# First layer of an eight-core backbone kernel: the norm's shift enters as biases, and loads and sums ahead of it are re-ordered

## The chip, the cores and the metric

The kernel runs on the 8 cores of one Trainium2 chip. Each core computes one sample of the batch, all with the same program and the same weights, so the cores don't talk to each other but read from shared memory at the same time. The time is device microseconds of the slowest core, the median of 3 runs. Engines are TensorE (PE, with PEld its weight loads), VectorE (DVE), ScalarE (ACT), GpSimd (POOL) and SyncE (SP).

## What is computed

Four layers on 2048 latent tokens and 256 context tokens of width 1024. Only the head of layer 0 matters here:

```python
for l in range(DEPTH):
    mod = silu_c @ w_mod[l] + b_mod[l]
    sh1, sc1, g1, sh2, sc2, g2 = [m[:, None, :] for m in jnp.split(mod, 6, axis=-1)]
    ...
    hx = modulate(rms_norm(x, norm1_g[l]), sh1, sc1)      # z * (1 + scale) + shift
    if l % 2 == 0:
        hc = modulate(rms_norm(xc, norm1_g[l]), sh1c, sc1c)
        out_x, out_c = even_mixer(hx, hc, ...)
    ...

def even_mixer(hx, hc, w_in, ...):
    px = hx @ w_in                       # u (pooling) | q | k | v
    ...
    q = axial_rope(q, ang_r, ang_c)
    k = axial_rope(k, ang_r, ang_c)
    y_pool = multiscale_pool(u, pool_w, pool_scale)
    y_attn = window_attention(q, k, v, kc, vc, sink)
```

`multiscale_pool` subtracts each token from a mean of its neighbours, so a constant added to u cancels there.

## The kernel before

Activations lie transposed: X (residual, f32) and H (bf16, input of the matmuls) are [128, 8, tokens], eight chunks of 128 channels. Tokens come in five tiles: the context tile CTX (number 4, 256 tokens, columns 2048 and on) and tiles 0 to 3 of 512 tokens. A block is 128 tokens; blocks 16 and 17 are the context's.

The work of each engine is a list of **units**, named by kind, layer and place: `st` sums the squares of a norm over TensorE's ones, `mod` is one slab of 512 columns of `w_mod` (slabs 0 and 1 of a layer are the shift of norm 1, slabs 2 and 3 its scale), `K`, `V`, `Q`, `U` are the input projection (one bank of PSUM each: 8 matmuls of 512 tokens, V 32 matmuls of 128), `rp` is the rotation's permutation matmul, `sc` and `pv` the scores and values of one block and one key block, `bd` the pooling band of a block, `fold` and `O` the output projection, `s1` and `s2` the MLP. On the other engines, `sq` squares X on ScalarE, `ad` adds squares on GpSimd (six adds a tile), `nm` is one chunk of the norm (VectorE multiplies X by scale and by the root RST into TMP, ScalarE adds the shift and writes H), `ab` makes the scale's table AB, `dn`, `rc` and `fi` finish a block's softmax, `mk` masks, `head` makes the pooling weights PWT from PWF.

A planner (`Plan`, with the table `US` of costs and `needs()` for what each unit waits for) is run when the program is built and fixes each engine's order and the PSUM banks. Each engine then runs its list strictly in order: a unit that waits holds up all behind it on that engine. Waits are on counting semaphores, one for each kind.

Weights come as slabs of 8 x 128 x 512, f32 in memory and cast to bf16 by GpSimd's DMA queue into ten slots of 512 KB (WH, in pairs WR); `slot_of` places a slab, and its load waits for the last unit on what it displaces (`load_behind`), and for the mod slabs 4 to 11 of layer 0 also on a unit Q (`HOLD`). Loads of GpSimd's queue land in order. X, the rotation's tables roc and ros, and PWF are loaded by SyncE's queue; `X_BEHIND` says behind which unit of TensorE the later tiles of X are issued.

In layer 0 the order of GpSimd's queue is: constants (PRM the permutation, MSK, BDG, BOF the bands), mod slabs 0, 1, 2, 3, the kv slab (half a slab: K and V), then q behind `mod` 0, then u behind `mod` 1. The norm of layer 0 can't begin before slab 3, since `ab` needs the scale and the shift. Squares of CTX and tile 0 are summed whole by ones (8 matmuls, `by_ones`); those of tile 1 and later first go through the six adds on GpSimd and then take 2 matmuls. V's eviction is ScalarE's.

## Time and profile before

| | us |
|---|---|
| median of 3 runs | 3074.94 |
| lowest, highest | 3072.22, 3078.33 |
| profiled execution | 3071.71 |
| its span, slowest core (core 3) | 3070.1 |
| its spans, all cores | 3048.2 to 3070.1 |
| TensorE busy in the span | 2926.4 |

The page lists for each engine its busy time, and the trace each instruction with its start, duration, and the idle time of its engine before it with what ended that. TensorE is busy 95% of the span, so what counts is where it is not. "PEclk" in a stretch is the granted clock, 1.00 for 2.4 GHz and 0.50 for 1.2 GHz. L850 is the helper through which all matmuls go, L853 that of ScalarE, L856, L859 and L865 those of VectorE, L1732 the slab loads of GpSimd, L1757 its adds, L1777 SyncE's loads of X.

### The profile page before, as it was taken

Reading aid. Unit: us, or ns where it says so; the run is one execution under the profiler, and the core shown is the slowest. Engines: PE = TensorE matmul, PEld = TensorE weight load, DVE = VectorE, ACT = ScalarE, POOL = GpSimd, SP = SyncE. Lnnn points to the kernel's source line nnn. Section 1 sums busy time; section 2 is a strip of 40 time slices with the busy share of each in tenths; the row PEclk is TensorE's granted clock in tenths of the full one; section 3 lists DMA queues with packets and bytes.
Section 4 is the critical chain, followed back from the end, with each engine's and each line's share of the span. In section 5 each row is a group of like instructions: output and inputs, shape, how many; then the busy total and the mean of one; then the engine's idle time right before and its main releaser. Section 6 shows DMA issues by size and latency. Waiting matters only on the chain.

```text
span 3070.1 us, 43568 instructions; the slowest of 8 cores (3048.2 to 3070.1 us)
## 1 busy us (share of the span) xinstructions
PE 2926.4 (95%) x17932; PEld 1373.6 (45%) x17932; DVE 2022.0 (66%) x2992; ACT 1194.9 (39%) x1904; POOL 443.7 (14%) x394
## 2 busy tenths in 40 slices
PE   3999999999989999999999999999999989999996
PEld 2434545545544444555554434444444434444442
DVE  1866855666765588656669668656666568866657
ACT  3767411111565564111137565111127446411113
POOL 1313200000320112000013022000013011200003
PEclk8999999999999999999999999999999999999998
DMA  9690365312244744753312112673323484142112
GB/s 177 123 136 1 56 99 94 56 28 37 48 75 121 143 96 72 110 83 56 48 28 35 28 28 42 88 114 60 49 35 63 115 151 84 14 68 42 28 28 110
DMA packets 210918, 220.22 MB, mean 72 GB/s; under 512 B 13088, under 2 KB 183584, under 8 KB 210720
## 3 DMA queue, kind: packets, MB, share of 16 engines
q0 software_dynamic: 143136, 147.97, 32.8%
q1 hardware_dynamic: 67584, 69.47, 8.6%
q8 instruction: 141, 2.31, 0.3%
...
## 4 chain that ended last, share of the span: by engine, by line
PE 78%; DVE 9%; DMA 5%; ACT 3%; POOL 2%; issue 1%; SPq 1%; POOLq 0%; DVEq 0%; ACTq 0%
PE ps L850 78%; DVE TMP L859 3%; DVE X L859 2%; DMA gscratch<-gst 2%; DVE yb L856 2%; DMA wr<-w_mod 1%; POOL HF L1757 1%; DMA g<-gscratch 1%; DVE outb L859 1%; SPq L1816 1%; DVE hid L856 1%; POOL H L1757 1%; DMA wr<-w 1%; ACT HF L853 1%; ACT H L853 1%
## 5 line engine op out<-in xcount | busy, mean ns | idle before, releaser
L850 PE MATMUL ps<-H,wr 128*128 128x512 bf16 (+1 forms) x6624 | 1400.2, 368 | 10.9 <-DMA wr<-w 4.1
L859 DVE SCALAR_TENSOR_TENSOR X<-ps,MODV,X 128x512 f32<-128x512 f32 (+1 forms) x1296 | 903.5, 717 | 162.3 <-PE ps L850 98.2
L850 PE MATMUL ps<-hid,wr 128*128 128x512 bf16 (+1 forms) x4608 | 981.7, 369 | 16.6 <-DVE hid L856 14.8
L850 PEld LDWEIGHTS ps<-H,wr 128*128 128x128 bf16 x6624 | 640.4, 98 | 722.5 <-issue 28.1
L853 ACT ACTIVATE RB<-ps 128x512 f32<-128x512 f32 (+1 forms) x648 | 369.6, 572 | 1339.8 <-PE ps L850 1300.4
L856 DVE TENSOR_TENSOR hid<-RB 128x512 bf16<-128x512 f32 (+1 forms) x576 | 406.2, 709 | 535.6 <-ACT RB L853 535.0
L850 PEld LDWEIGHTS ps<-hid,wr 128*128 128x128 bf16 x4608 | 449.1, 98 | 512.3 <-DVE hid L856 16.7
L1757 POOL TENSOR_TENSOR HF<-HF 128x512 f32<-128x512 f32 (+1 forms) x152 | 206.0, 1355 | 520.7 <-ACT HF L853 506.2
L859 DVE SCALAR_TENSOR_TENSOR TMP<-X,AB,RST 128x512 f32<-128x512 f32 (+1 forms) x296 | 228.3, 805 | 24.7 <-ACT H L853 12.4
L853 ACT ACTIVATE H<-TMP,AB 128x512 bf16<-128x512 f32 (+1 forms) x296 | 196.2, 688 | 93.6 <-DVE TMP L859 93.2
L853 ACT ACTIVATE HF<-X 128x512 f32<-128x512 f32 (+1 forms) x304 | 175.4, 602 | 114.6 <-DVE X L859 55.9
L853 ACT ACTIVATE P<-ps 128x1024 bf16<-128x1024 f32 x160 | 157.7, 1023 | 95.3 <-PE ps L850 94.6
L1732 POOL DMA_DIRECT2D wr<-w x64 | 52.5, 820 | 971.2 <-PE ps L850 971.2
L850 PE MATMUL ps<-H,wh 128*128 128x512 bf16 (+1 forms) x656 | 144.1, 371 | 11.7 <-ACT H L853 6.9
L850 PE MATMUL ps<-g,w 128*32 128x512 bf16 (+1 forms) x2304 | 133.7, 377 | 18.2 <-DMA g<-gscratch 13.7
L856 DVE TENSOR_TENSOR w<-ID,DWT 128x1024 bf16<-128x1024 bf16 x72 | 91.8, 1278 | 78.6 <-PE ps L850 78.5
L1732 POOL DMA_DIRECT2D wr<-w_mod x48 | 42.4, 886 | 507.4 <-PE ps L850 507.3
L1757 POOL TENSOR_TENSOR H<-HF 128x512 bf16<-128x512 f32 (+1 forms) x76 | 101.7, 1339 | 33.5 <-ACT HF L853 22.4
L850 PEld LDWEIGHTS ps<-H,wh 128*128 128x128 bf16 x656 | 63.4, 99 | 85.5 <-ACT H L853 6.8
L850 PEld LDWEIGHTS ps<-g,w 128*32 128x32 bf16 x2304 | 56.9, 98 | 89.6 <-issue 30.2
L859 DVE SCALAR_TENSOR_TENSOR gst<-RB,ps 128x512 bf16<-128x512 f32 (+1 forms) x72 | 46.7, 654 | 65.4 <-PE ps L850 46.9
L853 ACT ACTIVATE yb<-ps,VEC 128x512 f32<-128x512 f32 (+1 forms) x72 | 46.8, 657 | 102.1 <-PE ps L850 102.1
...
## 6 DMA issues: line engine op xcount, KB each, us to landing
wr<-w POOLq DMA_DIRECT2D x64, 1024.0 KB, 11.0
wr<-w_mod POOLq DMA_DIRECT2D x48, 1024.0 KB, 9.3
g<-gscratch SPq DMA_DIRECT2D x256, 135.0 KB, 3.2
...
X<-xT SPq DMA_DIRECT2D x4, 2048.0 KB, 12.0
wr<-pw POOLq DMA_DIRECT2D x8, 1024.0 KB, 8.5
...
```

The costliest lines, as they stand in the source:

```text
L850: return self.carry(self.engine.matmul(*args, **kw))
L853: return self.carry(self.engine.activation(*args, **kw))
L856: return self.carry(self.engine.tensor_tensor(*args, **kw))
L859: return self.carry(self.engine.scalar_tensor_tensor(*args, **kw))
L1732: e.dma_start(slab_ap(slab), slab_src(slab)).then_inc(slab_in[slot_of(slab)[0]], 16)
L1757: e.tensor_tensor(out, piece(a, ti), piece(c, ti), ALU.add).then_inc(pool_ad, 1)
L1816: e.dma_start(G4[m % 3][32 * j:32 * j + 32, :, 0:n + 28], src).then_inc(g_in[m % 3], 16)
```

## The change

1. The first norm of layer 0 leaves the shift out: ScalarE copies TMP to H. The shift enters behind the projection. A VectorE unit `sh` makes SHIFT (bf16) from mod slabs 0 and 1; a TensorE unit `bi` multiplies it by the kv slab (`bi` 0) and by the q slab (`bi` 1); VectorE copies the products to BKV and BQ and adds them in the evictions of K, Q and V of layer 0. U needs none. V's eviction moves from ScalarE to VectorE, in layer 2 too.
2. GpSimd's queue in layer 0 becomes: mod 2, mod 3, kv, u, mod 0, mod 1, constants, q. The constants, and on SyncE's queue PWF and the first roc and ros, wait for `mod` 3 (the scale's second slab).
3. Tile 1's squares are summed by ones, and X's tile 1 is issued behind `bi` 0 instead of the first Q of CTX.
4. The bands of CTX and tile 0 (`bd`) wait on TensorE for the last Q of their tile, since U now comes long before Q, and `bd` writes H.
5. With new units, costs and streams, the planner lays out every engine anew, up to the second half of layer 2.

```diff
 def by_ones(l, nrm, ti):
-    return (l, nrm, ti) in ((0, 0, CTX), (0, 0, 0), (DEPTH, 0, 3))
+    return (l, nrm, ti) in ((0, 0, CTX), (0, 0, 0), (0, 0, 1), (DEPTH, 0, 3))
...
-            return pair(0, slab[2] + 1 if slab[2] < 4 else 3 + slab[2] % 2), 2
+            return pair(0, {0: 4, 1: 3, 2: 3, 3: 1}.get(slab[2], 3 + slab[2] % 2)), 2
...
+MOD_FIRST = [2, 3, 0, 1] + list(range(4, 12))
...
-            s["proj"] += kv + q + u if ti in (CTX, 0) else kv + u + q
+            if (l, ti) == (0, CTX):
+                early = (kv, u, q)
+            elif (l, ti) == (0, 0):
+                s["proj"] += [early[0][0], kv[0]] + early[1] + u + [early[0][1], kv[1]] + early[2] + q
+            else:
+                s["proj"] += kv + q + u if ti in (CTX, 0) else kv + u + q
...
+            if l == 0 and tile_of_block(u[2]) in (CTX, 0):
+                out.append(("PE", ("Q", l, tile_of_block(u[2]), 3)))
...
+CONSTS_BEHIND = ("mod", 0, 3)
+TABLES_BEHIND = ("mod", 0, 3)
-X_BEHIND = {1: ("Q", 0, CTX, 0), 2: ("Q", 0, 0, 0), 3: ("Q", 0, 0, 3)}
+X_BEHIND = {1: ("bi", 0, 0), 2: ("Q", 0, 0, 0), 3: ("Q", 0, 0, 3)}
...
+                elif k == "bi":
+                    if ahead("DVE", ("sh", 0)):
+                        e.wait_ge(dve["sh"], 1)
...
+                    if u[2] == 0:
+                        for c in range(8):
+                            e.matmul(ps[0][:, 0:2], w[:, c, 0:128], SHIFT[:, c, :], start=c == 0, stop=c == 7)
+                        for s in range(2):
+                            for c in range(8):
+                                mm = e.matmul(ps[0][:, 128 + 128 * s:256 + 128 * s], SHIFT[:, c, s:s + 1].broadcast_to([128, 128]), w[:, c, 128:256],
+                                              start=c == 0, stop=c == 7)
+                    else:
+                        for j in range(4):
+                            for c in range(8):
+                                mm = e.matmul(ps[0][:, 2 * j:2 * j + 2], w[:, c, 128 * j:128 * j + 128], SHIFT[:, c, :], start=c == 0, stop=c == 7)
+                    mm.then_inc(pe["bi"], 1)
...
+                        if (l, nrm) == (0, 0):
+                            a = e.activation(H[:, c, t0:t0 + n], tb, AF.Copy)
...
+                elif k == "sh":
...
+                    e.tensor_copy(SHIFT[:, :, :], MODV2[0][:, 0:16].rearrange("p (j s) -> p j s", s=2)).then_inc(dve["sh"], 1)
...
+                    if l == 0:
+                        vb = BKV[:, 128 + 128 * s:256 + 128 * s].unsqueeze(1).broadcast_to([128, n // 128, 128])
+                        e.tensor_tensor(V[:, t0 // 128:(t0 + n) // 128, :], pb, vb, ALU.add).then_inc(dve["V"], 1)
+                    else:
+                        e.tensor_copy(V[:, t0 // 128:(t0 + n) // 128, :], pb).then_inc(dve["V"], 1)
...
+                        e.scalar_tensor_tensor(RB[r][:, :], pb, bias, ROC[:, :], ALU.add, ALU.mult)
...
+                        e.scalar_tensor_tensor(UB[n % 2][:, :], pb, bias, ROS[:, :], ALU.add, ALU.mult).then_inc(dve[k], 1)
...
+                    elif ahead("PE", CONSTS_BEHIND):
+                        e.wait_ge(pe["mod"], NTH[CONSTS_BEHIND])
...
+                    else:
+                        e.wait_ge(pe["mod"], NTH[TABLES_BEHIND])
                     e.dma_start(PWF[:, :, :], pool_wt[l // 2]).then_inc(pwf_in, 16)
```

GpSimd's queue at the start of the program, before (wr and wh are slots; the four w_mod are slabs 0, 1, 2, 3, then kv, q, u):

```order
L1739 DMA PRM<-permc 128x128
L1740 DMA MSK<-masks 128x256
L1741 DMA BDG<-bands 128x1536
L1742 DMA BOF<-bando 128x64
L1732 DMA wr_57<-w_mod 128x8x512
L1732 DMA wr_58<-w_mod 128x8x512
L1732 DMA wr_59<-w_mod 128x8x512
L1732 DMA wr_60<-w_mod 128x8x512
L1732 DMA wh_46<-w_in 128x8x256
L1732 DMA wr_57<-w_in 128x8x512
L1732 DMA wr_58<-w_in 128x8x512
```

And in the changed kernel (w_mod slabs 2, 3; kv, u; w_mod 0, 1; the constants; q):

```order
L1819 DMA wr_59<-w_mod 128x8x512
L1819 DMA wr_57<-w_mod 128x8x512
L1819 DMA wh_46<-w_in 128x8x256
L1819 DMA wr_58<-w_in 128x8x512
L1819 DMA wr_60<-w_mod 128x8x512
L1819 DMA wr_59<-w_mod 128x8x512
L1827 DMA PRM<-permc 128x128
L1828 DMA MSK<-masks 128x256
L1829 DMA BDG<-bands 128x1536
L1830 DMA BOF<-bando 128x64
L1819 DMA wr_57<-w_in 128x8x512
```

The slabs that the norm waits for move from third and fourth place, behind the constants, to first and second; q moves from sixth place to the last.

TensorE from the first slab to the first scores, before (H,ONES is `st`, SC `mod`; then K and V of CTX from wh_46, and Q of CTX from wr_57):

```order
L850 MATMUL ps<-SC,wr_57 128x2 x32
L850 MATMUL ps<-H,ONES 128x512 x8
L850 MATMUL ps<-SC,wr_58 128x2 x32
L850 MATMUL ps<-SC,wr_59 128x2 x32
L850 MATMUL ps<-SC,wr_60 128x2 x32
L850 MATMUL ps<-H,wh_46 128x256 x8
L850 MATMUL ps<-wh_46,H 128x128 x16
L850 MATMUL ps<-H,wr_57 128x256 x32
```

And in the changed kernel (K of CTX, K of tile 0, six U, `mod` 0, V of both, `mod` 1, `bi` 0, `rp`, `bi` 1, Q of CTX):

```order
L878 MATMUL ps<-H,wh_46 128x256 x8
L878 MATMUL ps<-H,wh_46 128x512 x8
L878 MATMUL ps<-wr_58,H 128x512 x48
L878 MATMUL ps<-SC,wr_60 128x2 x32
L878 MATMUL ps<-wh_46,H 128x128 x48
L878 MATMUL ps<-SC,wr_59 128x2 x32
L878 MATMUL ps<-SHIFT,wh_46 128x2 x8
L878 MATMUL ps<-wh_46,SHIFT 128x128 x16
L878 MATMUL ps<-ub_115,PRM 128x512
L878 MATMUL ps<-SHIFT,wr_57 128x2 x32
L878 MATMUL ps<-H,wr_57 128x256 x32
```

K of tile 0, six U and V of tile 0 now stand ahead of the first Q; before they stood behind the context's attention.

VectorE around the norm of tile 1, before (the last rows of `nm` 1 and what follows; us is the eviction of U):

```order
L859 SCALAR_TENSOR_TENSOR TMP_69<-X,AB_64,RST 128x512
L859 SCALAR_TENSOR_TENSOR TMP_70<-X,AB_64,RST 128x512
L859 SCALAR_TENSOR_TENSOR TMP_69<-X,AB_64,RST 128x512
L859 SCALAR_TENSOR_TENSOR TMP_70<-X,AB_64,RST 128x512
L865 CAST us_122<-ps 128x512
L865 CAST us_123<-ps 128x512
```

And in the changed kernel, from the first chunk of that norm (TMP is `nm`, RB and ub are Q's eviction, H<-ps,DN is `fi`, CAST H is `bd`):

```order
L887 SCALAR_TENSOR_TENSOR TMP_69<-X,AB_64,RST 128x512
L887 SCALAR_TENSOR_TENSOR TMP_70<-X,AB_64,RST 128x512
L887 SCALAR_TENSOR_TENSOR RB_67<-ps,BQ,roc 128x512
L887 SCALAR_TENSOR_TENSOR ub_115<-ps,BQ,ros 128x512
L884 TENSOR_TENSOR H<-ps,DN 128x4x128
L893 CAST H<-ps 128x4x128 x2
L887 SCALAR_TENSOR_TENSOR TMP_69<-X,AB_64,RST 128x512
L887 SCALAR_TENSOR_TENSOR TMP_70<-X,AB_64,RST 128x512
L887 SCALAR_TENSOR_TENSOR TMP_69<-X,AB_64,RST 128x512
L893 CAST H<-ps 128x4x128
L887 SCALAR_TENSOR_TENSOR TMP_70<-X,AB_64,RST 128x512
```

The evictions of the bands now stand between the chunks of tile 1's norm, where before its last four ran in one piece.

## Rows read from the trace of the kernel before

**Rows 1.** The page: its head, and TensorE's busy time.

```profile
span 3070.1 us, 43568 instructions; the slowest of 8 cores (3048.2 to 3070.1 us)
...
PE 2926.4 (95%) x17932; PEld 1373.6 (45%) x17932; DVE 2022.0 (66%) x2992; ACT 1194.9 (39%) x1904; POOL 443.7 (14%) x394
```

**Rows 2.** Windows: stretch, length, busy PE, PEld, DVE, ACT, POOL, PEclk, DMA, GB/s.

```profile
0.00:230.00 230.00, 169.79 (x1480) 79.43 (x1480) 123.19 (x210) 133.51 (x195) 44.96 (x48) 0.93 0.88 145
```

**Rows 3.** Timeline of TensorE, 0 to 130: start, us, instruction, [idle before, releaser].

```profile
29.06 1.01 PE L850 MATMUL ps<-SC,wr 128*128 128x2 bf16 x32 [14.06 <-DMA wr<-w_mod]
...
49.23 1.01 PE L850 MATMUL ps<-SC,wr 128*128 128x2 bf16 x32 [5.50 <-DMA wr<-w_mod]
...
60.87 3.73 PE L850 MATMUL ps<-H,wr 128*128 128x256 bf16 x32 [0.31 <-DMA wr<-w_in]
...
76.26 1.95 PE L850 MATMUL ps<-wh,H 128*128 128x128 bf16 x32
...
99.05 3.34 PE L850 MATMUL ps<-H,wh 128*128 128x512 bf16 x8 [3.71 <-DVE us L865]
```

**Rows 4.** DMA issues, windows from 38, 62, 75, 137, 210: KB, us to landing.

```profile
wr<-w_in POOLq DMA_DIRECT2D x1, 1024.0 KB, 28.5
...
X<-xT SPq DMA_DIRECT2D x1, 2048.0 KB, 12.3
...
X<-xT SPq DMA_DIRECT2D x1, 2048.0 KB, 10.5
...
ros<-ropes SPq DMA_DIRECT2D x1, 256.0 KB, 4.1
...
wr<-w_out POOLq DMA_DIRECT2D x1, 1024.0 KB, 13.4
```

**Rows 5.** Timeline of ScalarE, 0 to 130.

```profile
23.64 4.26 ACT L853 ACTIVATE H<-X 128x512 bf16<-128x512 f32 x8 [7.69 <-DMA X<-xT]
...
27.91 1.26 ACT L853 ACTIVATE PWT<-PWF,VEC 128x128 bf16<-128x128 f32 x4
...
64.07 1.39 ACT L853 ACTIVATE H<-TMP,AB 128x512 bf16<-128x512 f32 x2 [0.27 <-DVE TMP L859]
...
74.39 1.67 ACT L853 ACTIVATE HF<-X 128x512 f32<-128x512 f32 x3 [2.26 <-DMA X<-xT]
...
86.73 0.63 ACT L853 ACTIVATE RST<-RST 128x512 f32<-128x512 f32 x1
```

**Rows 6.** Timeline of VectorE, 0 to 130.

```profile
84.76 0.68 DVE L856 TENSOR_TENSOR ub<-ps,ros 128x512 bf16<-128x512 f32 x1
...
87.75 1.40 DVE L859 SCALAR_TENSOR_TENSOR TMP<-X,AB,RST 128x512 f32<-128x512 f32 x2
...
92.89 4.82 DVE L859 SCALAR_TENSOR_TENSOR TMP<-X,AB,RST 128x512 f32<-128x512 f32 x4 [0.62 <-ACT H L853]
...
106.97 1.41 DVE L859 SCALAR_TENSOR_TENSOR TMP<-X,AB,RST 128x512 f32<-128x512 f32 x2 [0.77 <-ACT RST L853]
```

**Rows 7.** Timeline of GpSimd: u's issue, first and last of tile 2's adds.

```profile
38.51 0.87 POOL L1732 DMA_DIRECT2D wr<-w_in  x1 [7.00 <-PE ps L850]
...
91.87 1.27 POOL L1757 TENSOR_TENSOR HF<-HF 128x512 f32<-128x512 f32 x1 [6.94 <-ACT HF L853]
...
100.50 1.27 POOL L1757 TENSOR_TENSOR H<-HF 128x512 bf16<-128x512 f32 x1 [0.20 <-ACT HF L853]
```

**Rows 8.** Timeline of TensorE: `mod` 4 and `mod` 11 of layer 0.

```profile
136.59 0.95 PE L850 MATMUL ps<-SC,wr 128*128 128x2 bf16 x32
...
208.99 0.95 PE L850 MATMUL ps<-SC,wr 128*128 128x2 bf16 x32
```

**Rows 9.** Windows: the wait for w_out, and a stretch of layer 2's head.

```profile
220.00:225.00 5.00, 2.46 (x19) 0.64 (x15) 1.38 (x2) 3.44 (x6) 0.00 (x0) 0.99 1.09 154
225.00:230.00 5.00, 4.75 (x21) 0.96 (x21) 1.38 (x2) 4.68 (x8) 0.00 (x0) 0.67 0.71 123
...
1620.00:1640.00 20.00, 18.16 (x109) 9.15 (x108) 19.59 (x23) 13.17 (x22) 9.36 (x6) 1.00 0.00 1
```

More of the change, by code:

```diff
@@ L147, in slab_of @@
         return ("mod", l, u[2])
-    if k in ("K", "V"):
+    if k in ("K", "V") or (k == "bi" and u[2] == 0):
         return ("kv", l)
+    if k == "bi":
+        return ("q", l)
     if k == "Q":
@@ L186, in slot_of @@
     return pair(l, 3) + slab[3] % 2, 1
+MOD_FIRST = [2, 3, 0, 1] + list(range(4, 12))
 def streams():
-    s = {k: [] for k in ("st", "rp", "S", "pv", "sc", "mod", "B", "proj", "bd", "out", "C", "A", "s2", "s1")}
+    s = {k: [] for k in ("st", "rp", "S", "pv", "sc", "bi", "mod", "B", "proj", "bd", "out", "C", "A", "s2", "s1")}
     s["st"] = [("st",) + n for n in NORMS]
-    s["mod"] = [("mod", l, j) for l in range(DEPTH) for j in range(12)]
+    s["mod"] = [("mod", l, j) for l in range(DEPTH) for j in (MOD_FIRST if l == 0 else range(12))]
+    s["bi"] = [("bi", 0, 0), ("bi", 0, 1)]
     for l in (0, 2):
@@ L226, in slab_users @@
     for l in range(DEPTH):
-        for k in ("mod0", "proj", "out", "A", "C", "mod", "s1", "s2"):
+        for k in ("mod0", "proj", "bi", "mod1", "out", "A", "C", "mod", "s1", "s2"):
             if k == "mod0":
-                part = [u for u in STREAMS["mod"] if u[1] == l == 0]
+                part = [u for u in STREAMS["mod"] if u[1] == l == 0 and u[2] in MOD_FIRST[:2]]
+            elif k == "mod1":
+                part = [u for u in STREAMS["mod"] if u[1] == l == 0 and u[2] not in MOD_FIRST[:2]]
             else:
@@ L270, in sided @@
 def sided():
-    act = {k: [] for k in ("head", "s1", "sq", "st", "nm", "sc", "rc", "V", "fold", "Ag", "Bi", "Bq", "lnm", "lnr", "lnp")}
-    dve = {k: [] for k in ("s1", "s2", "mod", "ab", "nm", "fo", "K", "Q", "rp", "U", "bd", "mk", "dn", "fi", "O", "A", "w4", "By", "lnv", "lnp", "C")}
+    act = {k: [] for k in ("head", "s1", "sq", "st", "nm", "sc", "rc", "fold", "Ag", "Bi", "Bq", "lnm", "lnr", "lnp")}
+    dve = {k: [] for k in ("s1", "s2", "mod", "sh", "bi", "V", "ab", "nm", "fo", "K", "Q", "rp", "U", "bd", "mk", "dn", "fi", "O", "A", "w4", "By", "lnv", "lnp", "C")}
     pool = {k: [] for k in ("consts", "taps", "ad", "nm")}
@@ L401, in needs @@
                 out.append(("PE", last_step(l, blocks_of(tiles_of(l)[q - 2])[-1])))
+            if l == 0:
+                out.append(("PE", ("bi", 0, 1)))
         elif k == "rp":
@@ L479, in needs @@
             out.append(("DVE", ("mod", l, 3 if u[1:] == (0, 0) else 11)))
+        elif k == "sh":
+            out.append(("DVE", ("mod", 0, 1)))
+        elif k == "V" and l == 0:
+            out.append(("DVE", ("bi", 0, 0)))
         elif k == "nm":
@@ L530, in needs @@
             out += [("PE", v) for v in load_behind(u[1])]
-        elif k == "consts" and l:
-            out.append(("ACT", ("lnp", l - 1, len(tiles_of(l - 1)) - 1, 7)))
+        elif k == "consts":
+            out.append(("ACT", ("lnp", l - 1, len(tiles_of(l - 1)) - 1, 7)) if l else ("PE", CONSTS_BEHIND))
         elif k == "taps":
@@ L537, in needs @@
             out.append(("PE", X_BEHIND[u[1]]))
-        elif k == "pwf" and l:
-            out.append(("ACT", ("lnp", l - 1, len(tiles_of(l - 1)) - 1, 7)))
+        elif k == "pwf":
+            out.append(("ACT", ("lnp", l - 1, len(tiles_of(l - 1)) - 1, 7)) if l else ("PE", TABLES_BEHIND))
         elif k == "rope":
@@ L556, in needs @@
         out.append(("PE", ("S",) + CONV[dwk(u) - 2]))
-    return out
+    if eng == "DVE" and k in ("K", "Q") and l == 0:
+        out.append(("DVE", ("bi", 0, int(k == "Q"))))
+    return out
+CONSTS_BEHIND = ("mod", 0, 3)
+TABLES_BEHIND = ("mod", 0, 3)
 EVEN_BLOCKS = [(l, b) for l in (0, 2) for b in q_blocks(l)]
-X_BEHIND = {1: ("Q", 0, CTX, 0), 2: ("Q", 0, 0, 0), 3: ("Q", 0, 0, 3)}
+X_BEHIND = {1: ("bi", 0, 0), 2: ("Q", 0, 0, 0), 3: ("Q", 0, 0, 3)}
 def banks_of(u):
@@ L965, in build @@
     BOF = ae("BOF", [128, 8, 8], BF16)
+    SHIFT = ae("SHIFT", [128, 8, 2], BF16)
+    BQ = ae("BQ", [128, 4, 2], F32)
+    BKV = ae("BKV", [128, 384], F32)
     au = Area(ar0)
@@ L1242, in tensor_program @@
                     mm.then_inc(pe["pv"], 1)
+                elif k == "bi":
+                    if ahead("DVE", ("sh", 0)):
+                        e.wait_ge(dve["sh"], 1)
+                    for v in empty:
+                        if ahead(*v):
+                            e.wait_ge(*emptied(*v))
+                    if u[2] == 0:
[10 more added lines that the diff above has]
+                    mm.then_inc(pe["bi"], 1)
                 elif k == "fold":
@@ L1576, in vector_program @@
                     pb = PS[PLAN.bank[u][0]][:, 0:n]
+                    if l == 0:
+                        bias = BKV[:, s:s + 1] if k == "K" else BQ[:, u[3], s:s + 1]
+                        if ahead("DVE", ("bi", 0, int(k == "Q"))):
+                            e.wait_ge(dve["bi"], NTH[("bi", 0, int(k == "Q"))])
                     if ti == CTX:
@@ L1788, in sync_program @@
                         e.wait_ge(act["lnp"], NTH[("lnp", l - 1, len(tiles_of(l - 1)) - 1, 7)])
+                    else:
+                        e.wait_ge(pe["mod"], NTH[TABLES_BEHIND])
                     e.dma_start(ROC[:, :], ropec[:, ti * 512:(ti + 1) * 512]).then_inc(roc_in, 16)
```

71 lines of the change are left out of this document (49 added, 22 removed).

## The prediction

> **What bounds the kernel now.** I read the page first, then busy time by windows, then each engine's timeline over the first 130 us, then the landings of the DMAs. TensorE is busy 2926.4 of 3070.1 us [rows 1], so 143.7 us is all that a new order can win, beside the half clock. Of it 230.00 − 169.79 = 60.2 us lies in the first 230 us [rows 2]. Up to 49.23 TensorE waits for one weight slab after another; only then can the first norm begin [rows 3]. Its copies to H last until 64.07 + 1.39 = 65.46 for tile 0 [rows 5], 16.2 us behind the last slab. Q of CTX starts at 60.87, as soon as its slab is there. A second hole ends at 99.05: K of tile 1 starts after 3.71 us of idling, and its 8 matmuls take 3.34 us, the half clock [rows 3]. What is late there is the norm of tile 1: X landed at 74.39, the root was ready at 86.73 + 0.63 = 87.36 [rows 5], and its last four chunks took VectorE 4.82 us from 92.89 [rows 6]. A third hole is at 220 to 225, a wait for the second w_out slab [rows 9].
>
> The forecast follows TensorE to K of tile 1, then to `mod` 4, then to w_out; at each point I set the time against the time before and the work done by then against the work done before.
>
> **The scale's slabs.** Before, by 29.06 [rows 3] the queues had brought the constants, one slab, X of CTX and tile 0, PWF, roc and ros: in bytes read some 7.2 MB. In the changed kernel the second slab of the scale needs two slabs and X: 7.5 MB. It lands at about 29, against 49.23. Bounds: 25 with an earlier start of GpSimd's queue, and 38 if the slabs get nothing until X is in at 23.64 [rows 5] and then 7.1 us each (4.5 slabs from 29.06 to 60.87 [rows 3]). 29 is nearest to what was moved by that time.
>
> **From there to `bi` 0.** The norm of both tiles took 16.2 us. Out of it go three evictions that stood between its chunks (−1.7), into it comes ScalarE's `head`, which has to wait for PWF: 1.26 us [rows 5] and its small start, +1.3. PWF is issued 1 us behind the slab and lands 4 us later (a table of the same size beside slab loads took 4.1 [rows 4]), just when ScalarE comes to it. So K of tile 0 starts at 29 + 15.8 = 44.8. It runs at half clock like the K at 99.05 (3.3), then six U of 1.73, 0.3 of them slow: 58.8. `mod` 0 (0.95), V of both tiles (48 matmuls at 1.95/32 [rows 3], in steady state 2.7), `mod` 1 (0.95), VectorE's two small steps (0.45) and `bi` 0 (24 matmuls, 1.1; bounds 0.6 for their columns alone and 2.2 at half clock): 65.0. The slabs needed on the way, kv, u, mod 0 and mod 1, are there 3.5, 7.1, 7.1 and 7.1 us after one another, with 3 us for the tables: the last at about 57, hidden behind U.
>
> **To the first Q.** The next unit in TensorE's order is the `rp` of K of tile 0, and VectorE must first do BKV, V, V, K and K of tile 0: 0.1 + 0.36 + 0.36 + 0.6 + 0.36 + 1.2 = 3.0 us, so TensorE idles until 68.0, and may lose its clock. I take an eviction of 512 columns as 0.6, the 0.68 of [rows 6] less its overlap with the next, with a bias or without. `bi` 1 ends at 69.2. The q slab is there: before, the same slabs in another order were all in when u was, at 38.51 + 28.5 = 67.0 [rows 4, 7]. Q of CTX takes 3.73 [rows 3] and 1.3 for the clock: 74.2, and Q of tile 0 begins.
>
> **The norm of tile 1.** Its X is issued behind `bi` 0, at 65 instead of 62, and needs 10.5 to 12.3 us [rows 4]: 76.5. ScalarE's squares (4.26 for eight [rows 5], two exponentials of 1.0 between them) end at 82.8; the sums by ones stand behind the third Q of tile 0 and end at 85.1 (1.73 instead of 0.43, but no adds on GpSimd); behind one reciprocal the root is ready at 87.2. Before it was 87.36. So nothing of the 20 us survives here: the head start is eaten by U, V and `bi` that were pulled ahead of X's issue. Then VectorE has eight chunks, one Q (1.2), one `fi` and three bands (0.6 each) until K of tile 1 may start. A chunk is 1.40/2 = 0.70, but 4.82/4 = 1.2 while GpSimd adds tile 2's squares, from 91.87 to 101.8 before [rows 6, 7] and from about 89.5 to 99 now. 1.4 + 1.2 + 1.8 + 3.6 + 0.6 + 3.6 = 12.2, so 99.4; one more band and `rp` free the first scores, which stand ahead of K: K at 101.3 (bound below: all chunks at 0.70, 97). That is 2.25 us later than 99.05. Done more than before at that point: three bands, the sums of tile 2 and two scores, 3 x 0.42 + 0.43 + 2 x 0.33 = 2.3 us. **Net at K of tile 1: 0.**
>
> The Trainium skill (GPSIMD Engine Reference, Specifications) says that GpSimd shares its SBUF interface with VectorE against instructions with two SBUF inputs. The slow chunks of rows 6 (X and RST, both in SBUF) agree; by that rule the biased evictions, one input in PSUM, keep their price, which is also what the sum takes.
>
> **To `mod` 4.** VectorE, the busiest here, could start tile 2's norm at 106.97 [rows 6]; now at 101.4, 5.5 us earlier, because the adds no longer wait for others. Up to the end of tile 3's norm it has 23.7 us of work instead of 20.8 (V's and K's evictions and masks moved in), waits 1.2 for K at half clock, and then has 1.8 less to `mod` 4. TensorE reaches `mod` 4 at about 135.3 instead of 136.59 [rows 8], with 1.1 us more work done: **−2.4**.
>
> **w_out.** Before, the second w_out slab was issued behind `mod` 11 at 208.99 [rows 8] and took 13.4 us [rows 4]; TensorE had 9.1 us of work for that time, stood 2.5 us in 220 to 225 and then ran 5 us at 0.67 [rows 9], 1.6 more. In the new order 10.3 us of work lie between `mod` 11 and that slab's first use, and the load queued just ahead of it is issued earlier. The hole shrinks to about 1 and the clock probably holds: **−2.5** (0 to −4.2).
>
> **Layer 2.** V's evictions, five of 0.6, go to VectorE, busy 19.59 of 20 us where TensorE loses 1.84 [rows 9]; two of them fall there: **+1** (0 to +3). ScalarE gains nothing that anyone waits for. The other reorderings, same work in another order, I take as 0 (±2).
>
> Sum: 0 − 2.4 − 2.5 + 1 = −3.9. The profiled execution took 3071.7, the median is 3074.9; the forecast is 3074.9 − 3.9 = 3071.0.
>
> **Rivals.** First, **the head start comes through**: tile 1's norm is not the limit that I made it. If its chunks run at 0.70 K of tile 1 starts at 97, −4.3; VectorE then goes ahead into tile 2 by the same, and one to two us more if the clock does not fall at the first `rp` (1.3). 3071 − 8 = 3063. For it: the adds overlap less if X's tile 2 lands later. Against it: VectorE was full in this stretch already.
>
> Second, **the q slab becomes the wait**, on the slower side. It is last in the queue now, and X of tile 1 is issued at 65, while it is on its way. The last 1.5 slabs to 60.87 took 11.6 us, 7.8 each [rows 3]; at that pace q lands at 29 + 4.5 x 7.8 (kv is half a slab) + 3 for the tables + 3.9 for the constants = 71, and with X beside it 73 to 78. From 69 on every us goes straight through the Q of tile 0, behind which the sums of tile 1 stand. At 78 it costs 9: 3080.
>
> The Trainium skill (DMA: Bandwidth & Descriptors, Queues, rings and completion order) says that a DMA engine takes the queues in turn, packet by packet, so X issued later still takes half from q. The X that ran beside u took 12.3, the next 10.5 [rows 4]; the trace agrees.
>
> Third, **the change does not do what it says**: the scale's slabs don't get through while X of tile 0 is loading, and land at 38. Everything from the first norm on shifts by 9: X of tile 1 is issued at 74, K of tile 1 starts near 110. −3.9 + 9 = 3080; at 33, half way, 3075.
>
> **How the numbers follow.** The forecast, with 3066 to 3077 from its bounds, 0.51; the first rival 0.24; the second 0.14; the third 0.11. What a measurement can tell from no change is about 0.2%, 6.1 us, so faster is below 3068.8 and slower above 3081.1. Faster: the first rival and a quarter of the forecast, 0.37. Slower: half of the second and third, and a small rest, 0.15. Same: 0.48. The range 3060 to 3081 leaves out a tenth on either side.
>
> **What would show it.** Right: the first `nm` at 30 to 32 instead of 51; K of tile 0 near 45; an idle gap of 3 us before the first `rp` behind `bi` 0; tile 1's X landing at 76 to 77; a gap of 8 to 10 us before K of tile 1, which starts at 100 to 102; `mod` 4 at 135; no more than 1.5 us of waiting for w_out. Wrong: K of tile 1 before 97 (first rival), Q of CTX released by the q slab after 71 (second), the scale's slab after 33 (third), or a hole in a later layer that was not there.

## The result, and the profile after

The changed kernel takes 3094.34 us (median of 4 runs, 3088.63 to 3213.23), against 3073.58 for the kernel before on the same chip. The ratio is 1.0054, with a 95% interval of 1.0040 to 1.0068: some 16.6 us slower (0.0054 x 3074). The forecast was 3071.0, its range ended at 3081, and "slower" had been given 0.15. The profiled execution took 3095.07 us. The 3213.23 is a slow execution, in which four cores ran at a lower granted clock (0.933 to 0.938, the others 0.98 to 0.99), and all ratios here are of fast ones alone.

The page, with the head and TensorE's line that stand in [rows 1] for the kernel before; the second part is the wait for tables that the chain now names:

```profile
span 3093.5 us, 43667 instructions; the slowest of 8 cores (3073.2 to 3093.5 us)
...
PE 2937.4 (95%) x17994; PEld 1380.9 (45%) x17994; DVE 2035.0 (66%) x3004; ACT 1185.5 (38%) x1894; POOL 436.1 (14%) x388
...
PE ps L878 78%; DVE TMP L887 3%; DVE X L887 2%; POOL HF L1845 2%; DVE yb L884 1%; DMA gscratch<-gst 1%; DMA wr<-w_mod 1%; DMA g<-gscratch 1%; DVE hid L884 1%; DVE outb L887 1%; DMA ros<-ropes 1%; POOL H L1845 1%; SPq L1908 1%; ACT HF L881 1%; ACT P L881 0%
```

TensorE's 95% tells nothing: it is a mean over 3 ms, and the damage is done in 200 us. So the timelines, first of TensorE on core 0 (start, us, instruction, idle before and its releaser), in the order of the events of [rows 3] and [rows 8]: the scale's two slabs, K of CTX and of tile 0, the first bias unit, the first `rp`, the second bias unit, Q of CTX, the sums of tile 2, K of tile 1, `mod` 4, two `rp`, `mod` 11, and the first matmul that needs w_out:

```profile
24.97 1.01 PE L878 MATMUL ps<-SC,wr 128*128 128x2 bf16 x32 [10.86 <-DMA wr<-w_mod]
31.45 1.01 PE L878 MATMUL ps<-SC,wr 128*128 128x2 bf16 x32 [5.47 <-DMA wr<-w_mod]
...
43.54 1.89 PE L878 MATMUL ps<-H,wh 128*128 128x256 bf16 x8 [7.64 <-ACT H L881]
49.69 3.60 PE L878 MATMUL ps<-H,wh 128*128 128x512 bf16 x8 [4.26 <-ACT H L881]
...
69.63 1.05 PE L878 MATMUL ps<-wh,SHIFT 128*128 128x128 bf16 x16
74.03 0.61 PE L878 MATMUL ps<-ub,PRM 128*128 128x512 bf16 x1 [3.35 <-DVE ub L887]
74.43 1.04 PE L878 MATMUL ps<-SHIFT,wr 128*128 128x2 bf16 x32
75.33 1.01 PE L878 MATMUL ps<-H,wr 128*128 128x256 bf16 x4
...
105.14 1.01 PE L878 MATMUL ps<-H,ONES 128*128 128x512 bf16 x2 [8.29 <-POOL H L1845]
...
108.11 3.60 PE L878 MATMUL ps<-H,wh 128*128 128x512 bf16 x8 [0.29 <-ACT H L881]
...
143.65 0.94 PE L878 MATMUL ps<-SC,wr 128*128 128x2 bf16 x32 [0.35 <-DMA wr<-w_mod]
...
157.90 0.61 PE L878 MATMUL ps<-ub,PRM 128*128 128x512 bf16 x1 [2.66 <-DVE ub L887]
...
198.11 0.61 PE L878 MATMUL ps<-ub,PRM 128*128 128x512 bf16 x1 [4.98 <-DVE ub L887]
...
230.22 0.94 PE L878 MATMUL ps<-SC,wr 128*128 128x2 bf16 x32
...
244.15 0.81 PE L878 MATMUL ps<-wr,PWT 128*128 128x512 bf16 x3 [1.21 <-DMA wr<-w_out]
```

The scale's slabs come at 24.97 and 31.45 instead of 29.06 and 49.23 [rows 3], so the change does what it says. By K of tile 1 nothing of that is left, and `mod` 11 ends 21 us later than in [rows 8] (the rows of before are of core 3, these of core 0; on the means below it is 18.8). ScalarE's timeline shows the first loss, at the scaled weights PWT, which stood without a wait in [rows 5], and the root of tile 1, at 92.05 instead of 87.36:

```profile
40.36 1.28 ACT L881 ACTIVATE PWT<-PWF,VEC 128x128 bf16<-128x128 f32 x4 [3.94 <-DMA PWF<-pool_wt]
...
91.42 0.63 ACT L881 ACTIVATE RST<-RST 128x512 f32<-128x512 f32 x1
```

VectorE's timeline shows the other two. The eviction of K of tile 2, then of tile 3, with the wait for the rotation table ROS in brackets:

```profile
156.43 0.75 DVE L887 SCALAR_TENSOR_TENSOR RB<-ps,BKV,roc 128x512 f32<-128x512 f32 x1 [5.33 <-DMA ros<-ropes]
157.10 0.74 DVE L887 SCALAR_TENSOR_TENSOR ub<-ps,BKV,ros 128x512 bf16<-128x512 f32 x1
...
196.64 0.75 DVE L887 SCALAR_TENSOR_TENSOR RB<-ps,BKV,roc 128x512 f32<-128x512 f32 x1 [6.27 <-DMA ros<-ropes]
197.31 0.74 DVE L887 SCALAR_TENSOR_TENSOR ub<-ps,BKV,ros 128x512 bf16<-128x512 f32 x1
```

The chain that ended last runs through all three (core 0, start, us, what):

```profile
32.55 7.78 DMA PWF<-pool_wt
...
146.29 0.67 DVE ub L887
...
147.39 8.95 DMA ros<-ropes
...
156.43 0.75 DVE RB L887
...
184.86 0.67 DVE ub L887
...
185.96 10.59 DMA ros<-ropes
...
196.64 0.75 DVE RB L887
```

Read it so: the last Q of a tile leaves PSUM (`ub` at 146.29), and only then may SP overwrite ROC and ROS, since each has one buffer; K of the next tile needs them at once. On core 0 of the kernel before, ROC and ROS of tile 2 took 3.9 and 4.1 us, issued at 137.39 and 137.76, ahead of the next weight slab at 139.26. Now that slab is issued at 145.14 and the tables at 147.02 and 147.39, behind it. The DMA issues of that stretch, KB and us to landing, for tile 2, and then for tile 3:

```profile
roc<-ropec SPq DMA_DIRECT2D x1, 256.0 KB, 7.9
ros<-ropes SPq DMA_DIRECT2D x1, 256.0 KB, 8.9
...
roc<-ropec SPq DMA_DIRECT2D x1, 256.0 KB, 9.4
ros<-ropes SPq DMA_DIRECT2D x1, 256.0 KB, 10.6
```

The queues' packets show how the time is lost. q1 is the tables' queue, q0 that of the slabs; packets, MB and share are given for a stretch of core 0. First 139.7 to 142 before, where the tables have the engines nearly to themselves; then, in the kernel after, 147 to 151, in which the tables are issued and no packet of q1 moves; then 152 to 155, where both queues move:

```profile
q1 hardware_dynamic: 205, 0.36, 41.0%
q0 software_dynamic: 8, 0.01, 12.2%
...
q0 software_dynamic: 598, 0.60, 109.2%
...
q0 software_dynamic: 268, 0.27, 58.9%
q1 hardware_dynamic: 238, 0.44, 49.2%
```

So the tables lose twice. On the mean of the cores their first packet moved 1.2 us after the issue of ROC before and 4.0 us after it now, and from there to the landing of ROS it took 3.0 us before and 5.7 now. What delays the first packet isn't shown.

Over the eight cores VectorE's gap ahead of K of tile 2 is 5.4 us (2.3 to 6.7) where it was 1.5, and ahead of K of tile 3 it is 4.8 (2.6 to 6.9) where it was 2.3.

The next table gives the time at which a unit left PSUM (the end of its last instruction on VectorE; its place is found by counting VectorE's instructions on each core's timeline, and each number is the mean of eight cores). Its last four columns are experiments 1 to 4, below.

| | before | after | 1 | 2 | 3 | 4 |
|---|---|---|---|---|---|---|
| first chunk of the first norm | 51.4 | 32.7 | 33.4 | 31.8 | 32.7 | 38.4 |
| K of tile 0 | 77.5 | 72.8 | 69.1 | 71.7 | 68.5 | 74.2 |
| K of tile 1 | 103.3 | 111.9 | 108.1 | 111.1 | 107.7 | 113.2 |
| K of tile 2 | 141.6 | 156.9 | 152.6 | 150.5 | 146.9 | 157.6 |
| `mod` 11 | 209.9 | 228.7 | 224.0 | 217.2 | 213.6 | 229.1 |
| K of CTX, layer 2 | 1599.9 | 1617.7 | 1611.4 | 1607.4 | 1600.7 | 1619.2 |
| group 10 of layer 2's MLP | 2023.9 | 2044.8 | 2038.5 | 2034.2 | 2027.9 | 2045.5 |
| last output | 3057.1 | 3077.6 | 3072.1 | 3067.4 | 3061.3 | 3080.2 |

Each column is one execution, and they are not all of one chip. The same code can stand about 1 us apart in two of them (the first chunk at 52.6 instead of 51.4 in runs 7 and 8, which are the kernel before up to there), so a difference of 1 us between columns says nothing.

So a head start of 18.7 us becomes a delay of 8.6 at K of tile 1 and of 18.8 at `mod` 11, and from there to the end only 1.7 is added.

### The profile page after: what moved, and what is told of

It is laid out like the page before. It is cut to its first block, busy times and chain, and to the rows that moved or that the text cites. A ratio compares the mean times of both kernels' runs of the same rounds, so it can differ in the third digit from the quotient of the medians.

```text
span 3093.5 us, 43667 instructions; the slowest of 8 cores (3073.2 to 3093.5 us)
## 1 busy us (share of the span) xinstructions
PE 2937.4 (95%) x17994; PEld 1380.9 (45%) x17994; DVE 2035.0 (66%) x3004; ACT 1185.5 (38%) x1894; POOL 436.1 (14%) x388
## 4 chain that ended last, share of the span: by engine, by line
PE 78%; DVE 10%; DMA 5%; ACT 3%; POOL 2%; issue 1%; SPq 1%; POOLq 0%; DVEq 0%; ACTq 0%
PE ps L878 78%; DVE TMP L887 3%; DVE X L887 2%; POOL HF L1845 2%; DVE yb L884 1%; DMA gscratch<-gst 1%; DMA wr<-w_mod 1%; DMA g<-gscratch 1%; DVE hid L884 1%; DVE outb L887 1%; DMA ros<-ropes 1%; POOL H L1845 1%; SPq L1908 1%; ACT HF L881 1%; ACT P L881 0%
## 5 line engine op out<-in xcount | busy, mean ns | idle before, releaser
L887 DVE SCALAR_TENSOR_TENSOR TMP<-X,AB,RST 128x512 f32<-128x512 f32 (+1 forms) x296 | 238.2, 839 | 31.6 <-ACT RST L881 20.6
L881 ACT ACTIVATE H<-TMP,AB 128x512 bf16<-128x512 f32 (+1 forms) x256 | 170.6, 691 | 61.8 <-DVE TMP L887 61.3
L1819 POOL DMA_DIRECT2D wr<-w x64 | 52.6, 822 | 993.5 <-PE ps L878 981.5
```

The source lines that it names most:

```text
L881: return self.carry(self.engine.activation(*args, **kw))
L887: return self.carry(self.engine.scalar_tensor_tensor(*args, **kw))
L1819: e.dma_start(slab_ap(slab), slab_src(slab)).then_inc(slab_in[slot_of(slab)[0]], 16)
```

## The experiments

Two theories went into them. **T**: the time is lost to three small loads that now run beside weight slabs. **R**: the new order of the work and the longer evictions lose it, and a wait for a table only stands where another wait would. All ratios are to the kernel before on the same chip. Runs 1 to 4 were made on one chip, 5 to 8 on a second and 9 to 12 on a third, and the times differ by a few us from chip to chip, so ratios are what is compared.

**1. PWF early.** The order is kept.

```diff
-                    else:
-                        e.wait_ge(pe["mod"], NTH[TABLES_BEHIND])
                     e.dma_start(PWF[:, :, :], pool_wt[l // 2]).then_inc(pwf_in, 16)
```

> The kernel after, its order kept word for word; PWF of layer 0 is issued at the start (as in the kernel before) instead of behind the slab of mod 3. Theory T (the loss comes from small tables that are loaded beside weight slabs: PWF in the head, ROC and ROS at tiles 2 and 3): ScalarE's idle time of 3.94 us for PWF is gone, K of tile 0 on TensorE moves from 49.69 to about 45.8, and 3 to 4 us of it reach the end: 3094.3 becomes about 3090.8. Rival R (the time is lost to the new order of the work and to VectorE's longer evictions, and the waits for tables only stand where another wait would): K of tile 0 moves as well, but the next step waits for the X load or for VectorE, and the time stays at 3094.3 within 1 us.

Measured: 1.0042 (1.0027 to 1.0056), 3.7 us less than the kernel after by the ratios. The intervals overlap, but the trace is plain. ScalarE's wait is gone and K of tile 0 starts at 44.32 on core 0:

```profile
35.00 1.26 ACT L881 ACTIVATE PWT<-PWF,VEC 128x128 bf16<-128x128 f32 x4
```

3.8 us are still there at K of tile 1, and 4.7 at `mod` 11 (table). T holds here.

**2. Rotation tables a tile ahead.** Half a weight slot is free during layer 0's attention; the tables of even tiles go there. (The first `w1` slab, which takes the slot next, also waits for the last Q of tile 2; that line is not shown.)

```diff
+    RO2 = at("ro2", [128, 2, 512], F32, wr0 + 4096)[0]
...
+for _u, _v in ((("rope", 0, 1), ("x", 1)), (("rope", 0, 2), ("x", 3))):
+    _sp.remove(_u)
+    _sp.insert(_sp.index(_v) + 1, _u)
...
-                    if ti:
+                    if l == 0 and ti >= 2:
+                        e.wait_ge(dve["Q"], NTH[("Q", l, ti - 2, 3)])
+                    elif l == 0 and ti == 1:
+                        pass
+                    elif ti:
                         e.wait_ge(dve["Q"], NTH[("Q", l, ti - 1, 3)])
```

> The kernel after, its order kept but for two issues on SP's queue; in layer 0 the rotation tables of even tiles have a pair of buffers of their own (in half a weight slot that is free there), so that tile 1's tables are issued right behind tile 1's X and those of tiles 2 and 3 a tile ahead. Nothing else is changed. T: VectorE's waits ahead of K of tile 2 and of K of tile 3 (5.4 and 4.8 us, mean of the cores) fall below 1 us, TensorE's idle 2.66 at 157.90 and 4.98 at 198.11 go, and the time falls by 8 us (5 to 10) to about 3086. R: the waits go as well, but other ones take their place within the layer (slabs of mod, evictions on VectorE), and the time falls by 2 us or less.

Measured: 1.0020 (1.0006 to 1.0034), 10.5 us less than the kernel after. The waits went from 5.4 and 4.8 us to none (in all eight cores the next instruction follows at once), 10.2 us together, and the time fell by as much, just over the 5 to 10 of T. The intervals of the two ratios do not touch. This is where R falls: it had said 2 us or less.

**3. Both.**

> The edits of the two runs above together. T: the two gains add up, 12 us less than the kernel after, about 3082, which leaves some 8 us over the kernel before for other causes (the order at the end of layer 0 and the head of layer 2). R: not under 3090.

Measured: 1.0006 (0.9997 to 1.0016), 14.8 us less than the kernel after. On another chip (run 12 below) it came to 1.0007. The two gains add up, 3.7 + 10.5 = 14.2, and all but 2 us of the 16.6 are accounted for. T had expected 12 us less, with some 8 left for other causes: the waits were worth more, and less is left. K of tile 0 and of tile 1 on TensorE, core 0, which started at 49.69 and 108.11 in the kernel after:

```profile
45.87 3.59 PE L882 MATMUL ps<-H,wh 128*128 128x512 bf16 x8 [4.46 <-ACT H L885]
...
104.09 3.60 PE L882 MATMUL ps<-H,wh 128*128 128x512 bf16 x8 [0.29 <-ACT H L885]
```

The evictions of K of tile 2 and of tile 3 on VectorE, core 0, at 156.43 and 196.64 in the kernel after, now without a wait:

```profile
146.92 0.74 DVE L891 SCALAR_TENSOR_TENSOR RB<-ps,BKV,ro 128x512 f32<-128x512 f32 x1
...
180.66 0.74 DVE L891 SCALAR_TENSOR_TENSOR RB<-ps,BKV,roc 128x512 f32<-128x512 f32 x1
```

Tile 3's tables, issued at 141.4 and 141.8 (means), still meet slabs and still take 7.8 and 8.9 us (means), against 3.2 and 3.6 in the kernel before; they are only asked for later. The DMA issues, KB and us to landing:

```profile
roc<-ropec SPq DMA_DIRECT2D x1, 256.0 KB, 7.5
ros<-ropes SPq DMA_DIRECT2D x1, 256.0 KB, 8.6
```

**4. Constants and all first tables back at the front**, the order otherwise kept: one part of the change undone.

```diff
+_po = PLAN.order["POOL"]
+_po.remove(("consts", 0))
+_po.insert(0, ("consts", 0))
...
-                    elif ahead("PE", CONSTS_BEHIND):
-                        e.wait_ge(pe["mod"], NTH[CONSTS_BEHIND])
...
-                    else:
-                        e.wait_ge(pe["mod"], NTH[TABLES_BEHIND])
```

> The kernel after with its order kept, but the constants, PWF and tile 0's rotation tables are issued at the start, ahead of the scale's slabs, as in the kernel before: this undoes the part of the change that moves constants and tables. T: the wait for PWF is gone, but the scale's second slab lands some 3 us later than 31.45, so K of tile 0 comes at 46 to 50 and the time is that of the kernel after within 3 us (3091 to 3097). R (the head's transfers were worth their move): the constants push the scale's slabs back to 38 or later, K of tile 0 comes after 52, and the time is 3097 or more.

Measured: 1.0057 (1.0042 to 1.0071), where the kernel after has 1.0054. The scale's second slab comes at 37.29 instead of 31.45, but PWT waits for nothing at 42.18, and K of tile 0 is only 1.4 us later on the means (51.49 on core 0). Both theories missed the slab (34.5 and 38 or later) and K (46 to 50, and after 52); the time is the one that T gave. So moving constants and tables bought 5.7 us for the first norm (38.4 and 32.7 in the table) and paid 3.9 back at once. With PWF among what is moved, the move is worth nothing that can be measured; without it (run 1) the ratio is 0.0015 lower than here, 4.6 us, though the two intervals overlap.

**5. Layer 2's V on VectorE alone**, in the kernel before, planned anew.

```diff
-            if u[0] in act:
+            if u[0] in act and u[:2] != ("V", 2):
                 act[u[0]].append(u)
-            if u[0] in dve:
+            if u[0] in dve and u[:2] != ("V", 0):
```

> The kernel before with one part of the change alone: the evictions of V of layer 2 are on VectorE instead of ScalarE (planned anew; the order is that of before up to V of the context tile in layer 2). T prices this at 1 to 3 us (from the kernel after, whose lead over the kernel before grows by 2.6 us across the attention of layer 2): ratio 1.0003 to 1.001. Rival R (the remaining difference has nothing to do with V): ratio 1.000.

Measured: 1.0024 (1.0012 to 1.0037), 7 us slower, far more than either theory had. The mean times of the eight cores stand 2.0 us behind the kernel before at K of CTX in layer 2 and 8.9 behind at group 10 of its MLP. This run moved two things, the evictions and the planner's order around them, so it asks for run 9.

**6. Tile 1's X earlier**, in the kernel of run 3: `X_BEHIND[1] = ("mod", 0, 0)`.

> The kernel of e3_both with tile 1's X issued behind mod 0 (about 61 us) instead of behind the first bias unit (66.3 us); the order is kept. T: with the tables' waits gone, K of tile 1 follows X of tile 1 by a fixed chain (squares, ones, root, eight products; issue 66.3 to K's eviction 107.7 is 41.4 us), so K of tile 1 comes 3 to 5 us sooner and the time falls by 2 to 4 us below that of e3_both, to a ratio of 0.9995. Rival: the X load shares the queues with the slab of q, the bias unit of q waits for it, and nothing is gained (ratio 1.0006 or more).

Measured: 1.0011 (1.0001 to 1.0022), no gain. Means of eight cores: X was issued at 60.8 instead of 65.3 and landed at 74.4 instead of 74.8, while the slab of q, already on its way, landed at 69.6 instead of 65.9. Runs 10 and 12 have the head of run 3 on a third chip, with X landing at 75.5 and 76.7 and the slab at 67.5 and 67.8. So the earlier issue won 0.4 to 2.3 us for X and cost the slab 1.8 to 3.7. In four of the eight cores the bias unit of q waits for that slab, as the rival had it (in one of eight in run 10). On core 0, the issue of that X (it took 11.4 us in run 3):

```profile
X<-xT SPq DMA_DIRECT2D x1, 2048.0 KB, 12.8
```

**7. The edit of run 2 in the kernel before.**

> The kernel before with the second pair of table buffers and the early issues of e2_tables_ahead, its order else kept. T: VectorE's waits ahead of K of tiles 2 and 3 are 1.5 and 2.3 us there (mean of the cores), so the same edit that brought some 10 us to the kernel after brings 2 to 4 us here: ratio 0.999. Rival (the edit helps for another reason than the waits for tables): it brings 8 us or more here too, ratio 0.997.

Measured: 0.9992 (0.9968 to 1.0016): inconclusive by the time. The waits of 1.5 and 2.3 us for the tables are gone from every core, yet from K of tile 1 to `mod` 11 it takes 106.9 us against 106.6. Other waits stand near them, for TensorE. On VectorE of core 0, behind K of tile 2, and at K of tile 3 itself, where it is 1.5 us in all eight cores:

```profile
140.83 0.69 DVE L869 CAST us<-ps 128x512 bf16<-128x512 f32 x1 [1.94 <-PE ps L854]
...
177.03 0.69 DVE L860 TENSOR_TENSOR RB<-ps,roc 128x512 f32<-128x512 f32 x1 [1.47 <-PE ps L854]
```

So R's idea, that another wait takes the place, fits these two waits of 2 us and was false of the two of 5. The middle of the ratio, 2.5 us less, is within the 2 to 4 us that T had expected, and its interval holds no change as well; what speaks against T here is the stretch on the traces.

**8. Tile 1's sums over ones alone**, in the kernel before, order kept (`by_ones` gets `(0, 0, 1)` behind the plan, and GpSimd's six additions are dropped).

> The kernel before with one part of the change alone: tile 1's sums of squares go over eight matmuls with ones instead of GpSimd's six additions and two matmuls; the order is kept. T: no difference that can be measured, ratio 1.000 (0.9993 to 1.0007): root of tile 1 comes 1 to 3 us sooner, K of tile 1 waits for TensorE's queue. Rival (this part carries a gain that the change has and that its losses hide): ratio 0.999 or below.

Measured: 1.0012 (1.0000 to 1.0024). On means of eight cores, from the first chunk of the first norm to K of tile 1 it takes 104.6 − 52.6 = 52.0 us, and 103.3 − 51.4 = 51.9 in the kernel before. No difference in the head. The ratio lies above the 0.9993 to 1.0007 of T; it allows a small loss, and no gain. The loss is not explained.

**9. Layer 2's V on VectorE with the order kept**, in the kernel before.

```diff
+for _u in [x for x in PLAN.order["ACT"] if x[:2] == ("V", 2)]:
+    _t = PLAN.begin[("ACT", _u)]
+    PLAN.order["ACT"].remove(_u)
+    _i = next(i for i, x in enumerate(PLAN.order["DVE"]) if PLAN.begin[("DVE", x)] > _t)
+    PLAN.order["DVE"].insert(_i, _u)
```

> The kernel before with its order kept, but V of layer 2 leaves PSUM over VectorE (at the same point of time in the plan) instead of ScalarE; e5_v2_dve had the same move with a new order and cost 7 us. Theory A (the move itself costs): 5 evictions of about 0.7 us on VectorE, in a stretch where VectorE follows TensorE closely: ratio 1.001 or more. Theory B (the new order that the planner makes around the moved evictions costs, not the eviction): ratio 1.000 to 1.0007.

Measured: 1.0007 (0.9997 to 1.0018). From K of CTX in layer 2 to group 10 it takes 425.2 us, against 424.0 in the kernel before and 430.9 in run 5. The same stretch takes 424.5 and 424.2 in runs 7 and 8, whose layer 2 is that of the kernel before, so 0.5 us is noise here. So the five evictions cost about 1 us, and the order that the planner made around them 5.7. B is right on the larger part; the ratio alone would fit A and B.

**10. Layer 2's V back on ScalarE**, in the kernel of run 3, order kept (the mirror of the edit above).

> The kernel of e3_both with its order kept, but V of layer 2 leaves PSUM over ScalarE as in the kernel before. A: the lead that e3_both loses across layer 2's attention (3.2 us, from +0.8 at K of the context tile to +4.0 at the eleventh MLP group of layer 2) shrinks by 2 us or more, ratio 0.9997. B: nothing changes, as the lead is lost to the order: ratio 1.0006 as e3_both.

Measured: 1.0001 (0.9990 to 1.0011), against 1.0007 (0.9997 to 1.0017) for run 12 on the same chip. The ratio lies between A and B, and the intervals cover each other. The stretch from K of CTX to group 10 is 427.5 us here and 427.2 in run 12: V's engine is not what costs the 3.2 us there (427.2 − 424.0), so what is left is the order, as B has it, by elimination.

**11. Masks and band matrices behind tile 1's X**, on top of run 10, with X issued as in run 6.

```diff
+                    if slab == ("q", 0):
+                        e.wait_ge(pe["mod"], NTH[("mod", 0, 1)])
+                        e.dma_start(MSK[:, :, :], masksd.rearrange("p (a b) -> p a b", a=2)).then_inc(msk_in, 16)
+                        e.dma_start(BDG[:, :, :], bandsd.rearrange("p (a b) -> p a b", a=12)).then_inc(bdg_in, 16)
```

> The kernel of e10_v2_act with tile 1's X issued behind mod 0 and the masks and band matrices (464 KB) issued behind it instead of ahead of the slab of q. The theory that the head is bound by the bytes ahead of tile 1's X (the last slab lands at 67.0 before, 67.4 after, 65.9 and 69.6 us in e3_both and e6_x1_early, and X of tile 1 at 73.0, 78.9, 74.8, 74.4): X of tile 1 lands at about 72, K of tile 1 is out at about 105.5 instead of 107.7, and the time is 2 us under e10_v2_act. Its rival: the slabs' own rate sets the landing, X lands at 74 as before, and nothing is gained.

Measured: 1.0011 (1.0001 to 1.0021), no gain. The slab of q landed at 64.0 (67.5 in run 10) and tile 1's X at 73.5 (75.5), as the byte theory has it, but K of tile 1 left PSUM at 108.1 against 108.5 in run 10. On the means the last square of tile 1 ended at 81.9 instead of 82.4, and its root was ready at 86.9 instead of 87.6: most of the gain is lost on ScalarE. In its order two exponentials of the context's scores stand between the squares of tile 1, and they wait for TensorE, whose Q of CTX starts no earlier (70.6 in both). On core 0, where that wait was 1.27 us in run 10:

```profile
71.14 2.19 ACT L898 ACTIVATE H<-X 128x512 bf16<-128x512 f32 x4 [25.84 <-DMA X<-xT]
77.46 1.94 ACT L898 ACTIVATE P<-ps 128x1024 bf16<-128x1024 f32 x2 [4.13 <-PE ps L895]
```

That a new order would turn the earlier X into time was not tried.

**12. Run 3's kernel once more**, as the measure of runs 9 to 11.

> The kernel of e3_both once more, on the chip of the three runs above, as their measure: ratio 1.0006 within 0.0008.

Measured: 1.0007 (0.9997 to 1.0017).

No version beat the kernel before by more than the measurement can tell. The best of the changed kernels, run 10, equals it.

## Why the prediction was wrong

Two terms of the sum failed, the larger one first. Both are the price of a small load that is issued behind a slab.

**The larger step that failed** is in "Layer 2": "The other reorderings, same work in another order, I take as 0 (±2)." They cost 10.5 us by run 2, in the waits for the rotation tables of tiles 2 and 3. In the new order the slab held behind the third Q of tile 1 is issued 1.9 us ahead of tile 2's tables (143.7 and 145.6, means of the cores), where it was issued 1.9 us behind them (137.9 and 136.0), and the slab before it lands at 147.4, not at 137.8. ROC and ROS together took 9.7 us from the first issue to the last landing where they had taken 4.3. That these waits cost the time is shown by run 2, with the order kept; that the slab issued ahead is what slows the tables is read from the traces, as no run moved that slab back behind them. None of the rivals had this mechanism. The list of signs had it, as "a hole in a later layer", but it is in the same layer, two tiles on.

**The smaller step that failed** is in "From there to `bi` 0": "PWF is issued 1 us behind the slab and lands 4 us later (a table of the same size beside slab loads took 4.1 [rows 4]), just when ScalarE comes to it." It was issued 1.1 us behind the slab, and took 7.8 (8.1 on the mean of the cores). The 4.1 was misread: that table had gone out 1.5 us ahead of the next slab (core 0), the slab before it was at its end (it landed 1.4 us behind the table's issue on the mean of the cores, at 137.8, and 2.3 behind it on core 0), and from 139.7 on the tables' queue moved 0.36 MB beside 0.01 of the slabs'. The issues and landings around the row would have told so. From this price came a wait of 3.94 us; run 1 takes it away and gets 3.7 back.

**Point by point, core 0.**

- The scale's second slab: 29 forecast, 31.45 measured, within the bounds of 25 and 38. Some 1.3 of the 2.45 were in the forecast's own figures: 7.5 MB at the pace of 7.2 MB by 29.06 gives 30.3, not 29. The third rival is out.
- K of tile 0: 44.8 forecast, 49.69 measured. Of the 4.9, 2.45 are the slab's, 3.94 PWF's, and the norm itself took 14.3 (49.69 − 31.45 − 3.94) where the sum had 15.8.
- `bi` 0 ended at 70.7 instead of 65.0; the distance from K of tile 0 was 21.0, where the sum had 20.2. The gap before `rp` was 3.35 (3.0 forecast). The bias units cost 1.26 and 1.04 (1.1 and 1.2).
- The slab of q was not a wait, and Q of CTX followed the second bias unit at once, at 75.33. The second rival is out. It lands at 67.4 on the mean (67.0 was the forecast).
- Tile 1's X was issued at 70.76 and took 9.3 us, a little under the 10.5 of rows 4. Root at 92.05 instead of 87.2: the 4.9 of K of tile 0, passed on.
- K of tile 1 started at 108.11, not at 101.3. Root to K took 16.1 instead of 14.1. "A gap of 8 to 10 us" before it: 8.29, but TensorE idled there for GpSimd's additions, ahead of the sums of tile 2 (105.14); the scores behind them then waited 0.64 for VectorE, and K 0.29 for ScalarE. The chain that the prediction had followed, over VectorE, ended less than 1 us behind the additions, so the right length owes something to luck. In run 3, without the wait for PWF, it starts at 104.09: so 4 of the 6.8 us are PWF's, and the rest is 2.0 between root and K and the slab's 2.45 less the norm's 1.5.
- From there to `mod` 4 the forecast had a gain of 2.4. On means of the cores, with the prediction's own counts of the work done, the delay is 8.6 − 2.3 = 6.3 at K of tile 1 and 144.2 − 137.5 − 1.1 = 5.6 at `mod` 4: a gain of 0.7.
- From `mod` 4 to `mod` 11 the forecast had nothing. Measured: the delay grows from 6.7 to 18.8. In run 3 it grows from 2.5 (140.0 − 137.5) to 3.7. This is the tables of tiles 2 and 3.
- w_out: TensorE waits 1.21 us at 244.15, and its clock stays at 1.00 in that stretch. "No more than 1.5 us" was right. Here the window from 240 to 250:

```profile
240.00:245.00 5.00, 3.57 (x22) 1.05 (x23) 1.02 (x2) 4.97 (x9) 0.00 (x0) 1.00 1.10 154
245.00:250.00 5.00, 3.44 (x27) 1.87 (x27) 1.87 (x3) 3.98 (x7) 0.00 (x0) 1.00 0.60 113
```

TensorE is nevertheless only 70% busy in it, where [rows 9] had 2.46 of 5 us and then 5 us at a clock of 0.67. From `mod` 11 to the last O of tile 0 it takes 51.8 us instead of 52.4 (means), so of the 2.5 at most 0.6 came.

- Layer 2: +1 forecast with 0 to +3; measured 3.1 across its attention (427.1 against 424.0 from K of CTX to group 10), at the upper end, and by runs 9 and 10 probably from the order, not from V's evictions.

**The main claim of the sum held.** "The head start is eaten" ahead of tile 1: with both waits removed, a lead of 18.7 us at the first norm is a delay of 4.4 at K of tile 1, with 2.3 us more work done by then, by the prediction's own count. The reason given was right as far as it went, tile 1's X issued later behind the work that was pulled ahead. Most of the rest lies between root and K: on the means the root of tile 1 is ready at 86.6 in run 3 and 87.3 in the kernel before, but K starts at 102.6 and 98.7, with more of VectorE's work, the bands' evictions above all, now between the chunks of the norm (the sum had 14.1 us for this way, before it was 11.4). Run 6 shows another limit: the queues are full until then. In windows of core 0 of the kernel after, the last two columns (the DMA engines' share, and GB/s) say so:

```profile
20.00:40.00 20.00, 5.46 (x72) 2.82 (x72) 4.09 (x12) 6.79 (x15) 3.93 (x6) 1.00 1.14 166
40.00:60.00 20.00, 12.19 (x44) 5.17 (x45) 7.50 (x11) 8.13 (x16) 0.00 (x0) 1.00 1.14 168
```

The last of the slabs lands at 67.0 in the kernel before and at 67.4 in the kernel after, whatever their order, and tile 1's X behind it; fewer bytes ahead of it bring X sooner (run 11: 73.5 instead of 75.5), but by runs 6 and 11 that alone does not bring K of tile 1 sooner, as ScalarE's order has the exponentials of the context's scores between its squares.

The first rival of the prediction had leant on slow norm chunks that would run at 0.70 us. They did not: beside GpSimd's additions, the last six chunks of tile 1 took VectorE 3.19 and 4.50 us for three each (core 0, from 97.33 and 101.05).
